# Second mixer and experts: rotation inside the memory attention, a ninth weight slot, other scatter banks

## What was changed

- Mixer: VectorE's sums of squares, scaling and half of the rotation (tiles 0 and 1) are put into steps 8, 9 and 10 of the memory attention; tiles 2 and 3 follow after it. ScalarE takes the root before its step 9. GpSimd adds the first masks after the projection's group 11, does the gains before it stores the last memory output, and VectorE's weight splits of `attend("a")` stand one step later.
- Layer norm and router: operands are walked in another order of the same elements, the logits of tile 2 stand before the turning of tile 3, the table of Exp is asked for earlier, and the first round of max reads PSUM, without a copy.
- Experts: nine slots instead of eight, the ninth filled once the positions are turned; the first gather goes in pieces of 3, 2, 2 and 1 blocks between the first groups; the low half of the second output half is taken after the first scatter piece is added; other scatter banks; the gate of the next pair is turned after scatter piece 4; one block of the gather sits elsewhere. The rows of the last layer norm are loaded near the end into a slot.
- End: VectorE does the last addition alone, and the last tile goes out in two halves. In the first mixer's end one split moves ahead of a norm step.

```diff
-        (slot4, SP, SG, SGT, xst, ga, actT, ye, acc, affT, wrk, cum, posN, affN, m8, lmax, lsum), at_e = carve(work, 0, [
...
+        (slot4, SGT, SP, xst, ga, actT, ye, acc, posN, affN, m8, lmax, lsum, slot8), at_e = carve(work, 0, [
+            (KB, 512), (512,), (NT, P), (KB, P), (2, 512), (KB, P), (2, 512), (NT, DM),
+            (NT, NE), (NT, NE), (8,), (NT,), (NT,), (KB, 512)])
+        (affT, wrk, cum), _ = carve(work, at_e - 4096, [(512,), (512,), (512,)])
...
+        (SG,), at_e = carve(const, 2 * P, [(NT, P)])
...
-        eslot = [slot5, slot6, ring[2], ring[0], ring[1], ring[3], slot4, AT]
+        eslot = [slot5, slot6, ring[2], ring[0], ring[1], ring[3], slot4, AT, slot8]
...
+        lnrow2 = eslot[(12 * NE // 2 - 8) % ES].rearrange("p k n -> p (k n)")[:, 0:2 * DM].rearrange("p (a b) -> p a b", a=2)
...
-        scatter_banks = (0, 1, 6, 7, 3, 0, 1, 6)
-        scatter_after = (None, None, None, None, None, 0, 1, 2)
+        scatter_banks = (6, 3, 7, 0, 1, 7, 0, 1)
+        scatter_after = (None, None, None, None, None, 2, 3, 4)
+        first_banks = (0, 1, 7, 0)
...
                 elif c < 7:
                     sp.wait_ge(*l_pe("m31"))
+                elif c == 7:
+                    sp.wait_ge(*q_pe("logits"))
                 else:
-                    sp.wait_ge(*q_pe("logits"))
+                    sp.wait_ge(*q_pe("posN"))
...
-                if c == ES - 1:
-                    sp.wait_ge(*l_vec("x3"))
-                    for n, name in enumerate(("ln2_g_2", "ln2_b_2")):
-                        f_rowl.mark(sp.dma_start(lnrow2[:, n, :], T[name].broadcast_to([P, DM])), name)
-            for t in range(NT):
+            sp.wait_ge(*e_pe(f"group2.{NE // 2 - 1}"))
+            for n, name in enumerate(("ln2_g_2", "ln2_b_2")):
+                f_rowl.mark(sp.dma_start(lnrow2[:, n, :], T[name].broadcast_to([P, DM])), name)
+            for t in range(NT - 1):
                 sp.wait_ge(*f_vec(f"x{t}"))
...
-                    sp.wait_ge(*f_pool(f"x{t}"))
                 done.mark(sp.dma_start(out[t * P:(t + 1) * P, :], XR[:, t, :]), f"out{t}")
...
+            for n in range(2):
+                sp.wait_ge(*f_vec(f"x3{n}"))
+                done.mark(sp.dma_start(out[3 * P:4 * P, n * 512:(n + 1) * 512], XR[:, 3, n * 512:(n + 1) * 512]), f"out3{n}")
...
+            def gains(t):
+                pool.wait_ge(*r_vec(f"scaled{t}"))
+                x = qkN[:, t, 0:640].rearrange("p (h d) -> p h d", h=10)
+                pool.tensor_tensor(x[:, 0:8, :], x[:, 0:8, :], gain[:, 0:1, :].broadcast_to([P, 8, 64]), ALU.mult)
+                r_pool.mark(pool.tensor_tensor(x[:, 8:10, :], x[:, 8:10, :], gain[:, 1:2, :].broadcast_to([P, 2, 64]), ALU.mult), f"gain{t}")
+
+            pool.wait_ge(*p_act("e11"))
             for b in range(2):
...
                 square(b)
             square(2)
+            square(3)
             store_y("m", 2)
-            square(3)
+            for t in range(NT):
+                gains(t)
             store_y("m", 3)
-            for t in range(NT):
-                pool.wait_ge(*r_vec(f"scaled{t}"))
-                x = qkN[:, t, 0:640].rearrange("p (h d) -> p h d", h=10)
-                pool.tensor_tensor(x[:, 0:8, :], x[:, 0:8, :], gain[:, 0:1, :].broadcast_to([P, 8, 64]), ALU.mult)
-                r_pool.mark(pool.tensor_tensor(x[:, 8:10, :], x[:, 8:10, :], gain[:, 1:2, :].broadcast_to([P, 2, 64]), ALU.mult), f"gain{t}")
...
-            pool.wait_ge(*f_rowl("ln2_b_2"))
-            for t in range(NT - 1):
-                pool.wait_ge(*f_vec(f"mul{t}"))
-                f_pool.mark(pool.tensor_tensor(XR[:, t, 512:], acc[:, t, 512:], lnrow2[:, 1, 512:], ALU.add), f"x{t}")
...
             post_o(2)
             high_t(0)
             pre_o(2)
+            high_t(1)
             post_o(3)
-            high_t(1)
             high_t(2)
             pre_o(3)
...
             for i in range(11):
+                if i == 9:
+                    act.wait_ge(*r_vec("ss"))
+                    r_act.mark(act.activation(gst, gst, ACT.Sqrt, bias=eps, scale=1.0 / 64), "root")
                 softmax_step("m", i)
                 for g in groups_ended("m", i - 1):
                     evacuate2(g)
-            act.wait_ge(*r_vec("ss"))
-            r_act.mark(act.activation(gst, gst, ACT.Sqrt, bias=eps, scale=1.0 / 64), "root")
             for g in range(24, 28):
                 evacuate2(g)
...
-            root(l_act, l_vec, 3)
             copy_x(2, 0)
             copy_x(2, 1)
+            root(l_act, l_vec, 3)
+            act.activation(nmax[:, 0:1], one, ACT.Exp)
             copy_logits(0)
             copy_logits(1)
+            copy_logits(2)
             copy_x(3, 0)
-            copy_logits(2)
             copy_logits(3)
             act.wait_ge(*q_vec("less"))
             q_act.mark(act.activation(affN, affN, ACT.Exp), "exp")
...
-                q_act.mark(act.activation(acc[:, t, :].rearrange("p (q j) -> p q j", j=KB), XR[:, t, :].rearrange("p (j q) -> p q j", j=KB), ACT.Copy, scale=ALPHA), f"acc{t}")
+                q_act.mark(act.activation(acc[:, t, :].rearrange("p (q j) -> p j q", j=KB), XR[:, t, :].rearrange("p (j q) -> p j q", j=KB), ACT.Copy, scale=ALPHA), f"acc{t}")
+
+            def first_T(q):
+                act.wait_ge(*e_pe(f"x{q}.0"))
+                e_act.mark(act.activation(xst[:, 2 * q:2 * q + 2, :], psum[first_banks[q]][:, 0:256].rearrange("p (b c) -> p b c", b=2), ACT.Copy), f"x{q}.0")
...
-                    e_act.mark(act.activation(ga[:, f, :].rearrange("p (k q) -> p q k", k=4), psum[3 + 2 * f][:, :].rearrange("p (q k) -> p q k", k=4), ACT.Silu), f"silu{f}.{p}")
+                    e_act.mark(act.activation(ga[:, f, :].rearrange("p (k q) -> p k q", k=4), psum[3 + 2 * f][:, :].rearrange("p (q k) -> p k q", k=4), ACT.Silu), f"silu{f}.{p}")
...
-            for q in range(2):
-                slots_T(0, q)
+            for q in range(4):
+                first_T(q)
...
             def logits(t):
                 pe.wait_ge(*q_act(f"AT{t}0"))
-                pe.wait_ge(*(q_vec("AT31") if t == 3 else q_act(f"AT{t}1")))
                 for k in range(KB):
+                    if k == 4:
+                        pe.wait_ge(*(q_vec("AT31") if t == 3 else q_act(f"AT{t}1")))
...
             pe.wait_ge(*q_ld("wr"))
             for t in range(1, NT):
+                if t == 3:
+                    logits(2)
                 turn_l(t)
                 if t < 3:
                     logits(t - 1)
-            logits(2)
             logits(3)
...
+            def first_gather(blocks):
+
+                for b in blocks:
+                    if b == 0:
+                        pe.wait_ge(*e_vec("SP.0"))
+                    if b == 6:
+                        pe.wait_ge(*e_act("x0.0"))
+                    for t in range(NT):
+                        mm = pe.matmul(psum[first_banks[b // 2]][:, b % 2 * P:(b % 2 + 1) * P], XR[:, t, b * P:(b + 1) * P], SP[:, t, :],
+                                       start=(t == 0), stop=(t == NT - 1))
+                    if b % 2 == 1:
+                        e_pe.mark(mm, f"x{b // 2}.0")
...
+                    if not last and m == 4:
+                        turn_gate(p + 1)
...
                 for q in range(4):
+                    if p == 0 and q == 1:
+                        first_gather(range(3, 5))
                     if p == 0 and q == 2:
-                        gather(0, range(5, KB))
+                        first_gather(range(5, 7))
+                    if p == 0 and q == 3:
+                        first_gather(range(7, KB))
                         turn_gate(0)
                     loaded(q)
-                    if q % 2 == 0:
+                    if p == 0:
+                        pe.wait_ge(*e_act(f"x{q}.0"))
+                    elif q % 2 == 0:
                         pe.wait_ge(*e_act(f"x{q // 2}.{p}"))
                     if p and q == 0:
-                        pe.wait_ge(*e_vec(f"acc4.{p - 1}"))
-                        pe.wait_ge(*e_vec(f"acc7.{p - 1}"))
                         pe.wait_ge(*e_vec(f"yl1.{p - 1}"))
+                        pe.wait_ge(*e_vec(f"acc1.{p - 1}"))
...
                     if p and f == 0:
-                        pe.wait_ge(*e_vec(f"acc3.{p - 1}"))
+                        pe.wait_ge(*e_vec(f"acc5.{p - 1}"))
...
                 else:
-                    gather(p + 1, range(5))
+                    gather(p + 1, range(4))
                 turn(0)
                 turn(1)
                 if last:
                     kept(0, 3)
                 else:
-                    gather(p + 1, range(5, KB))
-                    turn_gate(p + 1)
+                    gather(p + 1, range(4, 5))
...
+                if not last:
+                    gather(p + 1, range(5, KB))
...
-            gather(0, range(5))
+            first_gather(range(3))
...
             low_t(0)
             pre_o(2)
+            low_t(1)
             weighed_o(3)
```

(157 more changed lines are left out.)

## The program it belongs to

```python
def gqa_attention(q, k, v, q_gain, k_gain, cos, sin):
    q = apply_rope(rms_norm(q, q_gain), cos, sin)
    k = apply_rope(rms_norm(k, k_gain), cos, sin)
    ...

def expert_choice_ffn(x, w_router, w_gate_up, w_down):
    B, T, D = x.shape
    cap = EC_CAPACITY_FACTOR * T // N_EXPERTS
    logits = jnp.einsum('btd,de->bte', x, w_router, preferred_element_type=jnp.float32)
    aff = jax.nn.softmax(logits, axis=-1)
    gate, idx = lax.top_k(jnp.swapaxes(aff, 1, 2), cap)
    bidx = jnp.arange(B)[:, None, None]
    xs = x[bidx, idx]
    h = jnp.einsum('becd,edf->becf', xs, w_gate_up)
    hg, hu = jnp.split(h, 2, axis=-1)
    ye = jnp.einsum('becf,efd->becd', jax.nn.silu(hg) * hu, w_down)
    ye = ye * gate[..., None].astype(ye.dtype)
    return jnp.zeros_like(x).at[bidx, idx].add(ye)

def second_block(x, mem, w_in, b_gate, na_rpb, gqa_q_gain, gqa_k_gain, w_mem_kv, w_branch, w_out,
              ln1_g, ln1_b, w_router, w_gate_up, w_down, ln2_g, ln2_b):
    ...
        z = jnp.einsum('bsd,df->bsf', x, w_in[l])
        q_na, k_na, v_na, q_g, k_g, v_g, q_m, gate_logits = jnp.split(z, _split_points(), axis=-1)
        ...  # y_na: neighbourhood attention, y_gqa: gqa_attention, y_mem: memory_attention
        branches = jnp.stack([y_na, y_gqa, y_mem], axis=2)
        proj = jnp.einsum('bsgk,gkd->bsgd', branches, w_branch[l])
        gates = jax.nn.sigmoid(gate_logits + b_gate[l]).reshape(B, S, N_BRANCH, D)
        merged = jnp.sum(gates * proj, axis=2)
        mix = jnp.einsum('bsd,de->bse', merged, w_out[l])
        x = layer_norm(DN_ALPHA * x + mix, ln1_g[l], ln1_b[l])
        ffn = expert_choice_ffn(x, w_router[l], w_gate_up[l], w_down[l])
        x = layer_norm(DN_ALPHA * x + ffn, ln2_g[l], ln2_b[l])
    return x

def reference(...):
    x = first_block(x, ...)   # gated delta rule + retention, then an MLP
    return second_block(x, mem_2, ...)
```

## Where the time went without the edit

| | |
|---|---|
| median of 3 runs | 2575.72 us (2574.85 to 2578.0) |
| the profiled execution | 2575.19 us, span 2573.3 us |
| TensorE (PE) busy | 2428.5 us, 94% |
| VectorE (DVE) busy | 1108.2 us, 43% |
| ScalarE (ACT) busy | 834.7 us, 32% |
| GpSimd (POOL) busy | 174.4 us, 7% |
| chain that ended last | PE 83%, DVE 8%, ACT 4%, DMA 3%, issue 2% |
| rotation on VectorE (L2726 to L2746) | 1647.8 to 1674.1 us |
| first gather matmul of the experts | 2085.66 us |
| first and second issue of weights after the eight slots were full | 2096.62 and 2100.8 us |
| start of the gate and up matmuls of two successive pairs | 2327.55 and 2385.24 us |
| last two half chunks of 1 MB | issued 2516.62 and 2517.10 us, the last landing 20.2 us later |
| last down matmul ends, last scatter begins | 2549.88 us |

### Profiler output for the unedited kernel

The page is one execution under the profiler, slowest core; times in us unless marked ns, Lnnn a source line. Parts: engine busy times, 40 slices in busy tenths (PEclk is TensorE's granted clock), DMA queues, the critical chain, the costliest instruction groups (busy, mean ns, idle before and its releaser), DMA issues.

```text
span 2573.3 us, 31308 instructions
## 1 busy us (share of the span) xinstructions
PE 2428.5 (94%) x13392; PEld 1820.3 (71%) x13392; DVE 1108.2 (43%) x1499; ACT 834.7 (32%) x1316; POOL 174.4 (7%) x159
## 2 busy tenths in 40 slices
PE   7999999999999999999999999887999979999997
PEld 5787788877777888878888878764778745444442
DVE  5747475444333424353344462657433631112213
ACT  6444535232233323243333343335422211101001
POOL 0202020211110000000000010210000000000000
PEclk9999999999999999999999999999999989999999
DMA  4112213132232324242222341331322479999995
GB/s 161 66 50 83 79 54 107 51 131 84 79 115 89 134 93 147 95 163 73 94 96 98 107 164 66 115 94 46 109 72 82 194 288 401 427 427 428 428 427 216
DMA packets 116809, 400.96 MB, mean 156 GB/s; under 512 B 6336, under 2 KB 24256, under 8 KB 103744
## 3 DMA queue, kind: packets, MB, share of 16 engines
q1 hardware_dynamic: 112512, 384.28, 39.0%
q0 software_dynamic: 4160, 14.68, 1.6%
HBM read 385.06 MB, written 13.89 MB: 155 GB/s over the span
## 4 chain that ended last, share of the span: by engine, by line
PE 83%; DVE 8%; ACT 4%; DMA 3%; issue 2%; SPq 1%; DVEq 0%; ACTq 0%
PE banks L94 19%; PE banks L96 18%; PE banks L95 18%; PE banks L2128 9%; PE banks L2157 4%; PE banks L2085 2%; PE banks L1694 1%; PE banks L1592 1%; DVE ring_split L88 1%; ACT halves_split L83 1%; DVE work L2896 1%; DMA work<-o_b 1%; PE banks L1598 1%; DMA work<-v_rows 1%; DVE const L2690 1%
## 5 line engine op out<-in xcount | busy, mean ns | idle before, releaser
L88 DVE TENSOR_TENSOR ring_split<-ring,halves_split 128x1024 fp32r<-128x1024 f32 x281 | 352.9, 1267 | 654.2 <-ACT halves_split L83 654.0
L94 PE MATMUL banks<-work_split,ring_split 128*128 128x512 f32 (+1 forms) x1560 | 623.5, 400 | 11.3 <-DVE activations_T_split L88 3.5
L95 PE MATMUL banks<-work_split,halves_split 128*128 128x512 f32 x1512 | 591.2, 391 | 0.0
L96 PE MATMUL banks<-activations_T_split,halves_split 128*128 128x512 f32 x1160 | 454.4, 392 | 0.0
L83 ACT ACTIVATE halves_split<-ring 128x1024 fp32r<-128x1024 f32 x281 | 292.7, 1053 | 313.7 <-PE banks L96 235.9
L94 PEld LDWEIGHTS banks<-work_split,ring_split 128*128 128x128 f32 x1560 | 295.0, 189 | 80.6 <-issue 12.3
L95 PEld LDWEIGHTS banks<-work_split,halves_split 128*128 128x128 f32 x1512 | 285.3, 189 | 56.8 <-issue 1.2
L96 PE MATMUL banks<-ring_split,work_split 128*128 128x512 f32 (+1 forms) x736 | 283.3, 385 | 0.0
L95 PE MATMUL banks<-halves_split,work_split 128*128 128x512 f32 x672 | 261.6, 389 | 0.0
L96 PEld LDWEIGHTS banks<-activations_T_split,halves_split 128*128 128x128 f32 x1160 | 218.9, 189 | 47.2
L96 PEld LDWEIGHTS banks<-ring_split,work_split 128*128 128x128 f32 x736 | 138.2, 188 | 27.9
(11 more groups left out here) (350 smaller groups left out, 3260.4 us busy)
## 6 DMA issues: line engine op xcount, KB each, us to landing
ring<-w_in_in SPq DMA_DIRECT2D x31, 2048.0 KB, 7.8
work<-w_gate_up_in SPq DMA_DIRECT2D x24, 2048.0 KB, 18.0
ring<-w_gate_up_in SPq DMA_DIRECT2D x24, 2048.0 KB, 18.4
ring<-w_down_in SPq DMA_DIRECT2D x20, 2048.0 KB, 10.1
work<-w_down_in SPq DMA_DIRECT2D x9, 2048.0 KB, 14.4
ring<-w_in_in SPq DMA_DIRECT2D x17, 1024.0 KB, 7.7
ring<-w_up_in SPq DMA_DIRECT2D x8, 2048.0 KB, 7.7
halves<-w_gate_up_in SPq DMA_DIRECT2D x8, 2048.0 KB, 19.3
```

Source lines behind the costliest of these rows:

```text
L88: s.mark(dve.tensor_tensor(R(dst), src, R(hi).bitcast(F32), ALU.subtract), what)
L94: pe.matmul(out, R(ll), R(rh), start=start, stop=False)
L95: pe.matmul(out, R(lh), R(rh), start=False, stop=False)
L96: return pe.matmul(out, R(lh), R(rl), start=False, stop=stop)
```

## Forecast, written ahead of the run

It took mixer and router as bound by TensorE with stops for VectorE, experts by TensorE and the weight stream nearly alike. Gains of 8 + 5.4 + 17 + 1.5 = 32 us gave 2543 us, range 2534 to 2553.

## Timing with the edit

The edit saved 1.7% of the run time.

The changed kernel takes 2531.43 us (median of 4, 2530.01 to 2534.56) against 2575.53 us (median of 4, 2574.85 to 2578.0): ratio 0.9828, 95% interval [0.9813, 0.9843], 44.1 us less. The profiled execution has a span of 2528.8 us against 2573.3, so 44.5 us to explain. TensorE is busy 2425.2 us, 3.3 us less than before: what went is nearly all idle time.

The account below looks back on a forecast made before the run.

Parts of the forecast that it names:

- the rotation alone, 8 us: Second mixer: VectorE's gaps in the memory attention let rotation end some 8 us earlier, against TensorE's 9.2 us stop; gain 8.
- The load of the rows for the banded (neighbourhood) attention keeps its stop: Mixer: the later 5.8 us for the banded rows stay, since that load follows the same turning.
- Norm, 2.7 us forecast: Layer norm: last operation takes 1.97 us against 1.30 with plain order; four lie on the chain, gain 2.7 us.
- Logits 2 us: Router: half of the 5.28 us of logits moves before the last tile, less a copy that shows up; gain 2.
- dropped copy 0.7 us: Router: the copy that the change drops gives 0.7 us.
- Experts, 17 us forecast: Expert stage: the scatter's shorter pairs would give some 18 us, but both floors come out near 17 us of gain.
- The first half of the step: Experts: fewer scatter stops of TensorE and hidden gate turning cut a pair from 57.7 to about 55 us, some 18 us.
- the floor: Experts: the weight stream at 427 GB/s needs 58.9 us for twelve chunks, more than a period, so the lead shrinks.
- the 9 us by which it ended ahead of need: Experts, kernel before: the weight stream ended near 2537, some 9 us before its weights were needed.
- 4.9 for the ninth chunk: Experts: the ninth chunk fills an idle stretch of the weight stream, leaving 4.9 us less to load later.
- 3 for the earlier first refill: Experts: the first refill of a weight slot starts about 3 us sooner.
- Tail, 1.5 us forecast: Kernel end: about 1.5 us gained, as VectorE no longer shares with GpSimd.

## Looking back

### Why the prediction was wrong: two moves in the mixer were not priced, and the weight stream bounds the experts earlier than assumed

The change took the kernel from 2575.53 to 2531.43 us, 44.1 us less; forecast was 2543 us, 32 less. The main cause of the measured outcome is the second mixer, which lost idle time of TensorE: its three moves put alone into the kernel before gave 26.4 us (2575.8 to 2549.37), and the two traces show 29.3 us gained from the end of the MLP to the end of the grouped attention. By the traces the experts gave 8.0 us, their tail 2.9, the router's logits and softmax 3.5, the choice of tokens 0.7; the merge gave 1.6 with its higher granted clock, and 1.5 were lost, half of it in the norm. Only the mixer's moves, the ninth slot and the scatter were each tried alone; the shares of the router, the norm and the tail are read from the traces.

- **The mixer was priced by the rotation alone, 8 us.** This is the step that failed. It saw that TensorE stood 9.2 us until the last rotated tile was there, and that VectorE had gaps in the memory attention. Both hold: the stop is 1.1 us after, the stretch is 10.0 us shorter, and with the rotation put back alone the kernel took 8.8 us more. But the diff moved two other things there, each by an edit of a few characters, and neither got a term:
  - *Masks.* Before, GpSimd's first two mask additions (8.84 us) ran at the start of the projection, beside VectorE's weight splits. Two of these took 4.54 and 4.43 us, the others of their shape 1.2, TensorE waited up to 5.6 us for a split, and its granted clock over the projection was 0.94, where it is 1.00 after. Later, the additions fall into a stretch in which TensorE does not wait for VectorE, though two splits beside them still take 3.83 and 2.84 us. Worth 6.9 us in the traces and 7.3 us when put back alone. In the Trainium skill, the page "SBUF — State Buffer", section "SBUF: two separate sides", says that a VectorE operation with two SBUF inputs and a GpSimd operation that reads SBUF lock each other out of a port pair for a whole instruction. The splits have two SBUF inputs, and each of the two that ran beside a mask addition of some 4.4 us took 4.4 to 4.5, so the trace agrees.
  - *Splits one step later.* Before, VectorE's low half of a split stood in the same step as ScalarE's high half. VectorE waited up to 2.04 us in it for ScalarE, and the next row maximum waited behind; ScalarE's exponentials wait for that maximum, and TensorE for ScalarE. Six steps of 5.74 us became about 3.6. Worth 12.4 us in the traces, 14.7 us when put back alone; part of that is granted clock, 0.95 before, 1.00 after and 0.89 with the splits put back.
- **The load of the rows for the banded (neighbourhood) attention keeps its stop.** Right: 5.8 us before, 5.9 after.
- **Norm, 2.7 us forecast from another order of walking.** Wrong: the operation took 1.97 to 2.08 us before and 2.07 to 2.28 after, a loss of 0.7 us in the stretch. The strided access moved from the output (128 elements apart) to the inputs (8 apart), it did not go. The same page of the Trainium skill, "SBUF — State Buffer", section "Door 1: The DMA port swizzle", puts free striding at up to 4 float32; 8 apart costs here, and the trace agrees.
- **Logits 2 us, dropped copy 0.7 us.** The mechanism was right and the first size low: 3.5 us from the last turning to the turned affinities, 9.0 before and 5.5 after. Part is the halved logits on the chain (5.28 us to 1.93, with 0.61 of a copy shown), part is ScalarE's load of its table for Exp (1.28 us), now done while it waits for the last tile. The copy gave 0.7.
- **Experts, 17 us forecast; 8.0 measured.** Each pair of experts reads twelve chunks of 2 MB, eight for gate and up, then four for down. The first half of the step held: a pair went from 57.7 to 55.3 us (forecast 55), and with the scatter's old banks and waits put back it takes 57.9. The stream of 427 GB/s was named as the floor as well, at 58.9 us for twelve chunks, and its 17 us were the 9 us by which it ended ahead of need, plus 4.9 for the ninth chunk and 3 for the earlier first refill. Three terms were off, 9 us together:
  - *Where the stream binds, 4.5 us.* The floor was set at the last down chunk. It binds sooner. A pair eats its eight gate and up chunks in 28 us, while the stream needs 8 x 4.9 = 39 us for them; so the last group of gate and up is where the lead runs out. In the changed kernel that group started at 2480.75 us when its weights had come. The last down chunk landed at 2500.3 us, 19.6 us later, but the rest of the pair took 27.5 us, to 2508.29. Counting from the last down chunk, with 3.5 us of matmuls behind it, left out 4.5 us.
  - *The lead before, 1.8 us.* The table of the kernel before gives 20.2 us from issue to landing of the last weights; these are the median of two half chunks; the last one took 22.1 and landed at 2539.2 us, not near 2537, so 7.2 us ahead of need and not 9.
  - *The stream's own gain, 2.6 us.* From the turned positions to its last landing it took 455.2 us before and 449.9 after, 5.3 less where 7.9 were assumed. The first refill came 2.1 us sooner (2096.62 - 2084.01 = 12.6 before, 2060.88 - 2050.38 = 10.5 after), and 87 chunks took 439.4 us where 88 had taken 442.6. Why one chunk less gave 3.2 and not 4.9 us stays open; the last norm's rows (1 MB) are now loaded in this stretch, and no run isolates them.

  With eight slots instead of nine the kernel took 3.7 us more by the medians, and with the old scatter 9.0 more, where seven pairs of 2.6 us would be 18.
- **Tail, 1.5 us forecast; 2.9 measured.** Right in kind. A tile of the last norm on VectorE takes 2.4 us (1.15 and 1.22) where it took 2.9 with the product at 2.21 beside GpSimd, and the second low half is no longer behind four statistics.

The two large misses had opposite signs, 21 us too little in the mixer and 9 too much in the experts; the sum was only 11.6 us off because they partly cancelled, and that is luck.

### What to carry to other kernels

Price every moved wait in a diff, also on an engine that is 7% busy: ask which engine's instruction now runs beside it, and look in the trace for one operation of a family that takes several times as long as its neighbours. In a chain that goes around several engines, a helper operation whose input is made in the same step blocks the queue for the whole round; one step later it is free. When a weight stream and an engine nearly tie, find the group of matmuls at which the lead of the loads is smallest, not the last one, and put the floor there.

### What the runs showed of the hardware that had not been expected

- A VectorE operation of 128x1024 with two SBUF inputs took 4.4 to 4.5 us instead of 1.2 while GpSimd added 128x1536 masks, both in the kernel before and in the changed kernel with the additions put back. In the changed kernel two such operations beside the additions took 3.83 and 2.84 us.
- ScalarE's Silu of 128x512 took 1091 ns on average with the strided side in SBUF, written 128 elements apart, and 594 ns with it in PSUM, read 4 elements apart. VectorE's operation with two SBUF inputs read 8 elements apart took 2.1 to 2.3 us, about as long as with the output 128 apart (1.97 to 2.08), against 1.28 for the one ahead of it with plain order.
- Short idle times of TensorE went with a lower granted clock: in the grouped attention it was 1.00 with steps of 3.6 us, 0.95 with steps of 5.74 us in the kernel before, and 0.89 with such steps in the changed kernel with the splits put back. TensorE was busy 46.32 us there in the kernel before and 48.96 us in the last one, so the same step length did not fix the loss.
